# Attention with exponential blocks stationary, and SiLU made of exponentials and a logarithm, in a hybrid sparse-attention layer on eight cores

**Profiler page.** How to read it: one execution, slowest core, us unless ns; L and a number is a source line. 1 busy time by engine, 2 the same in 40 slices (tenths; PEclk the granted TensorE clock), 3 DMA queues, 4 the chain that set the end, 5 groups by cost and what they waited for, 6 DMA issues and landing times.

```text
span 2380.9 us, 37458 instructions; the slowest of 8 cores (2369.5 to 2380.9 us)
## 1 busy us (share of the span) xinstructions
PE 2094.2 (88%) x10652; PEld 988.7 (42%) x10652; DVE 1138.7 (48%) x2017; ACT 1331.4 (56%) x2770; POOL 266.0 (11%) x215
## 2 busy tenths in 40 slices
PE   0168979998989989999999989999999999959999
PEld 0145444444444444444444444444444444424444
DVE  5664031453636546364645656555655544471111
ACT  0146136677877676776767665777765666640000
POOL 0011110101010010101001010110111010041330
PEclk9979989999999999999999999999999999979999
DMA  9973431201111110111101021332333120056884
GB/s 279 330 249 109 120 92 36 65 23 43 45 34 38 39 49 24 43 45 45 45 21 45 23 59 41 112 99 85 105 104 85 36 71 19 1 177 157 218 227 141
DMA packets 252180, 213.14 MB, mean 90 GB/s; under 512 B 27345, under 2 KB 216145, under 8 KB 249937
## 3 DMA queue, kind: packets, MB, share of 16 engines
q1 hardware_dynamic: 238162, 189.77, 28.8%
q10 hardware_dynamic: 13824, 20.98, 2.4%
HBM read 185.55 MB, written 25.17 MB: 89 GB/s over the span
## 4 chain that ended last, share of the span: by engine, by line
PE 77%; ACT 8%; issue 6%; DVE 4%; DMA 3%; SPq 2%; ACTq 0%; POOL 0%; DVEq 0%; POOLq 0%
PE ps L1074 34%; PE ps L1186 9%; PE ps L1088 5%; PE ps L1115 5%; PE ps L1125 5%; PE ps L1136 5%; PE ps L1016 4%; PE ps L1116 4%; ACT P L658 2%; DMA hT<-w_ada 2%; PE ps L1097 2%; ACT M L701 1%; PE ps L1080 1%; ACT L658 1%; DVE RP L768 1%
## 5 line engine op out<-in xcount | busy, mean ns | idle before, releaser
L1074 PE MATMUL ps<-hT,W 128*128 128x512 bf16 x4096 | 970.4, 382 | 15.9 <-ACT RP L693 15.7
L658 ACT ACTIVATE P<-ps,small 128x128 bf16<-128x128 f32 (+2 forms) x1088 | 456.9, 478 | 313.1 <-PE ps L1088 157.0
L1074 PEld LDWEIGHTS ps<-hT,W 128*128 128x128 bf16 x4096 | 396.6, 98 | 482.1 <-issue 38.1
L701 ACT ACTIVATE M<-ps 128x512 bf16<-128x512 f32 (+3 forms) x640 | 320.1, 534 | 132.2 <-PE ps L1125 115.6
L530 POOL CAST W<-stg 128x1024 bf16<-128x1024 f32 (+1 forms) x150 | 178.6, 1217 | 1700.7 <-PE ps L1074 1456.5
L898 DVE TENSOR_TENSOR P<-P,mask 128x512 bf16<-128x512 bf16 (+1 forms) x320 | 212.6, 681 | 194.7 <-ACT P L658 193.6
L933 DVE TENSOR_SCALAR_CACHE_REDUCE M<-RI,small 128x384 uint8<-128x384 f32 (+7 forms) x196 | 282.5, 1474 | 0.5
L1115 PE MATMUL ps<-P,RP 128*128 128x512 bf16 (+3 forms) x640 | 226.0, 354 | 45.1 <-DVE P L898 19.1
L1125 PE MATMUL ps<-RI 128*128 128x512 bf16 (+3 forms) x640 | 216.6, 350 | 29.7 <-ACT bmT L733 19.1
L1088 PE MATMUL ps<-RP 128*128 128x512 bf16 (+3 forms) x640 | 224.1, 353 | 8.7 <-ACT P L658 2.1
L1136 PE MATMUL ps<-M,RI 128*128 128x512 bf16 (+3 forms) x640 | 215.6, 349 | 14.0 <-ACT M L701 10.1
(11 more groups left out here) (120 smaller groups left out, 2056.9 us busy)
## 6 DMA issues: line engine op xcount, KB each, us to landing
stg<-w_in SPq DMA_DIRECT2D x144, 512.0 KB, 4.6
hT<-w_ada SPq DMA_DIRECT2D x32, 1024.0 KB, 23.1
M<-w_ada SPq DMA_DIRECT2D x64, 256.0 KB, 2.8
stg<-w_out SPq DMA_DIRECT2D x32, 512.0 KB, 7.1
M<-x SPq DMA_DIRECT2D x64, 256.0 KB, 5.4
out<-mask ACTq DMA_DIRECT2D x64, 256.0 KB, 5.0
RI<-x SPq DMA_DIRECT2D x10, 1024.0 KB, 17.8
mask<-x SPq DMA_DIRECT2D x4, 1024.0 KB, 10.1
```

The source lines that it names most:

```text
L658: ins = e.activation(out=Pt[k % 4][:, lo:hi], in_=PS[n % 3][:, lo:hi], func=AF.Exp, bias=biasc[:, bcol:bcol + 1], scale=1.0)
L701: e.activation(out=rts[nl % 3][:, 0:cw], in_=PS[n % 3][:, 0:cw], func=AF.Relu).then_inc(*a_ring.up(n))
L1074: ins = e.matmul(out=bank, lhsT=W[r][:, dh, :], rhs=hT[:, dh, i * 512:(i + 1) * 512], start=(dh == 0), stop=(dh == 15))
```

**Old kernel.**

| | us |
|---|---|
| median of 3 runs | 2383.78 (2382.89 to 2384.32) |
| the profiled execution, its own time | 2382.47 |
| its span on the slowest core (0) | 2380.9 |
| spans of the eight cores | 2369.5 to 2380.9 |
| PE busy | 2094.2 (88%), 10652 matmuls |
| ACT busy | 1331.4 (56%) |
| DVE busy | 1138.7 (48%) |
| mean granted TensorE clock | 0.974 of 2.4 GHz |

**Task.**

```python
h = rms_norm(x, g_norm) * (1 + scale) + shift            # (2048, 2048) on each core
qa, ka, va, za, q_idx, k_idx, w_idx, qb, kb, vb, zb = split(h @ w_in)
# 16 heads of 128: 8 "a" (keys chosen by the indexer's top-k score), 8 "b" (top-3 past blocks + own block)
q, k = rms_norm(q, ...), rms_norm(k, ...)                # for each head
p = softmax(masked(q @ k.T / sqrt(128) - slope * dist))
y = (p @ v) * silu(z)
out = x + gate * (concat(y) @ w_out)
```

**Patch.**

1. **PV with the exponentials stationary.** For each 128-query block of a tile, the 128 x 128 block of Pt is loaded as weights and V with a column of ones beside it moves (129 columns), so that the result is query by feature and its 129th column is the denominator. Blocks 0 and 1 of a group j go to bank 6, blocks 2 and 3 to bank 7. The matmul with ones goes away.
2. **Y.** DVE takes the reciprocal of the two denominator columns of a half and does, for each of two blocks, one scalar_tensor_tensor (128 columns): output times reciprocal times silu, into yt. It is done in halves: Y(j, 0) after tile HALF_K[j], when blocks 0 and 1 are complete, and Y(j, 1) after LAST_K[j]. The steps D of ACT and the buffer sd2 go away.
3. **YT in place of VT.** y comes out token by feature and is transposed (four 128 x 128 blocks) at a later step YT(j), which ACT copies to its place. v no longer needs a transpose.
4. **Projection groups v and z** move W and have blocks of hT stationary: 64 matmuls of 128 columns instead of 16 of 512, in token by feature.
5. **SiLU** in three ACT instructions, exponential of -z, logarithm of 1 + that, exponential of minus that, all in sd, and a product with z by DVE from PSUM. A Z step for each group, straight after it.
6. The planner's costs and distances of attention change (PV 0.24 for 0.44; 0.5 and 1.0 around Y(j, 1) for 1.0, 1.5 and 3.0 around D and Y).

```diff
     for m, g in enumerate(GROUPS):
         yield 1.75, ("H", m, 0)
-        if 11 <= m <= 14:
-            yield 0.3, ("VT", m - 11)
...
         yield 1.75, ("H", m, 1)
-        if m in (9, 15):
-            yield 0.0, ("Z", m // 12)
+        if g[0] == "z":
+            yield 0.0, ("Z", int(g[1]))
...
-        yield 0.44 * w, ("PV", k)
+        yield 0.24 * w, ("PV", k)
+        if k == HALF_K[j]:
+            yield 0.0, ("Y", j, 0)
         if k == LAST_K[j]:
+            yield 0.5, None
+            yield 0.0, ("Y", j, 1)
             yield 1.0, None
-            yield 0.0, ("D", j)
-            yield 1.5, None
-            yield 0.0, ("Y", j)
-            if j < 3:
-                yield 3.0, None
+        if j and i == 2:
+            yield 0.25, ("YT", j - 1)
+    yield 2.0, None
+    yield 0.25, ("YT", 3)
...
             if g == "z":
-                return a_proj.at("z", pp, i)
+                return v_proj.at("z", pp, i)
... ACT
-                    elif s[0] == "D":
-                        e.activation(out=sd2, in_=den_ps, func=AF.Ln).then_inc(*a_den.up("ln", a, j))
-                        e.activation(out=sd2, in_=sd2, func=AF.Exp, scale=-1.0).then_inc(*a_den.up(a, j))
...
+                        if m == 0 and p:
+                            e.wait_ge(*v_proj.at("z", p - 1, 3))
...
-                            e.activation(out=szT[p % 2][:, tc * 512:(tc + 1) * 512], in_=PS[BANK[p, m]], func=AF.Silu).then_inc(*a_proj.up("z", p, tc))
+                        e.wait_ge(*t_proj.at(p, m))
+                        e.wait_ge(*(v_proj.at("z", p, tc - 1) if tc else v_norm.at(p, 7)))
+                        e.activation(out=sd, in_=PS[BANK[p, m]], func=AF.Exp, scale=-1.0).then_inc(*a_proj.up("exp", p, tc))
+                        e.wait_ge(*a_proj.at("exp", p, tc))
+                        e.activation(out=sd, in_=sd, func=AF.Ln, bias=1.0).then_inc(*a_proj.up("ln", p, tc))
+                        e.wait_ge(*a_proj.at("ln", p, tc))
+                        e.activation(out=sd, in_=sd, func=AF.Exp, scale=-1.0).then_inc(*a_proj.up("z", p, tc))
... DVE
-                        e.tensor_copy(out=vT[g % 2], in_=PS[BANK[p, m]]).then_inc(*v_proj.up("v", p, g))
+                        e.tensor_copy(out=Vv[par][:, 4 * g:4 * g + 4, 0:128],
+                                      in_=PS[BANK[p, m]].rearrange("p (b n) -> p b n", b=4)).then_inc(*v_proj.up("v", p, g))
+                    elif s[0] == "Z":
+                        e.wait_ge(*a_proj.at("z", p, tc))
+                        e.tensor_tensor(out=szt[par][:, tc * 512:(tc + 1) * 512], in0=PS[BANK[p, GROUPS.index("z%d" % tc)]], in1=sd,
+                                        op=ALU.mult).then_inc(*v_proj.up("z", p, tc))
...
-                        e.tensor_tensor(out=sd2, in0=sd2, in1=szT[a % 2][:, j * 512:(j + 1) * 512], op=ALU.mult).then_inc(*v_y.up("w", a, j))
-                        e.tensor_tensor(out=dst, in0=o_ps, in1=sd2, op=ALU.mult).then_inc(*v_y.up(a, j))
+                        e.wait_ge(*t_pv.at(a, HALF_K[j] + 2 * hf))
+                        e.reciprocal(out=rden[hf].unsqueeze(2), in_=o_half[hf][:, :, 128:129]).then_inc(*v_y.up("r", a, j, hf))
+                        for b in (2 * hf, 2 * hf + 1):
+                            tb = 4 * j + b
+                            e.scalar_tensor_tensor(out=yt[j % 2][:, b * 128:(b + 1) * 128], in0=o_half[hf][:, b % 2, 0:128], scalar=rden[hf][:, b % 2:b % 2 + 1],
+                                                   in1=szt[a % 2][:, tb * 128:(tb + 1) * 128], op0=ALU.mult, op1=ALU.mult).then_inc(*v_y.up(a, j, hf))
... PE
+                        if g in "vz":
+                            for b in (2 * hf, 2 * hf + 1):
+                                tb = 4 * i + b
+                                for dh in range(16):
+                                    ins = e.matmul(out=bank[:, b * 128:(b + 1) * 128], lhsT=hT[:, dh, tb * 128:(tb + 1) * 128], rhs=W[r][:, dh, :],
+                                                   start=(dh == 0), stop=(dh == 15))
...
-                        e.matmul(out=o_ps[:, c0:512], lhsT=Vv[a % 2][:, i, :], rhs=Pt[k % 4][:, c0:512], start=(i == 0), stop=(i == 4 * j + 3))
-                        e.matmul(out=den_ps[:, c0:512], lhsT=ones_bf, rhs=Pt[k % 4][:, c0:512], start=(i == 0),
-                                 stop=(i == 4 * j + 3)).then_inc(*t_pv.up(a, k))
+                        for b in range(c0 // 128, 4):
+                            if i == 0 and b % 2 == 0:
+                                if j:
+                                    e.wait_ge(*v_y.at(a, j - 1, b // 2))
+                            ins = e.matmul(out=o_half[b // 2][:, b % 2, 0:129], lhsT=Pt[k % 4][:, b * 128:(b + 1) * 128], rhs=Vv[a % 2][:, i, 0:129],
+                                           start=(i == 0 and b % 2 == 0), stop=(b % 2 == 1 and i == 4 * j + b))
+                        ins.then_inc(*t_pv.up(a, k))
```

More of the change, by code:

```diff
@@ L27 @@
 LAST_K = (3, 11, 23, 39)
+HALF_K = (1, 9, 21, 37)
+VW = 144
 SPAN = (128, 128, 256, 512, 512, 512, 512, 512)
@@ L246, in build_nc @@
         hT_t = sb("hT", [128, 16 * 2048], BF16)
-        RP_t = [sb("RP%d" % i, [128, 8192], BF16) for i in range(2)]
+        RP_t = [sb("RP%d" % i, [128, 6144 + 16 * VW], BF16) for i in range(2)]
         W_t = sb("W", [128, 8192], BF16)
@@ L322, in build_nc @@
         ksum = small[:, 374:382]
+        rden = [small[:, 430 + 2 * i:432 + 2 * i] for i in range(2)]
         scr = [dict(rmax=small[:, b:b + 1], rmin=small[:, b + 1:b + 2], w0=small[:, b + 2:b + 3], mid=small[:, b + 3:b + 4],
@@ L489, in sp @@
                         load_qi(tb)
-                    elif s[0] == "Y" and p <= 8:
-                        e.wait_ge(*v_y.at(p - 1, s[1]))
+                    elif s[0] == "YT" and p <= 8:
+                        e.wait_ge(*a_ring.at(RING[p, "YT", s[1]]))
                         e.dma_start(out=y_d[p - 1, :, s[1] * 512:(s[1] + 1) * 512], in_=yb[s[1]]).then_inc(*d_ys[s[1]].up(p - 1))
@@ L533, in pool @@
                 cast(n)
+            e.wait_ge(*t_mod.at("T", 3))
+            for par in range(2):
+                e.memset(Vv[par][:, :, 128:129], 1.0).then_inc(*p_const.up("vones"))
             e.wait_ge(*a_x.at("ss", 15))
@@ L1072, in pe @@
                                 e.wait_ge(*p_cast.at(9 + 4 * p + r, 1))
-                        for dh in range(8 * hf, 8 * hf + 8):
-                            ins = e.matmul(out=bank, lhsT=W[r][:, dh, :], rhs=hT[:, dh, i * 512:(i + 1) * 512], start=(dh == 0), stop=(dh == 15))
+                        if g in "vz":
[4 more added lines that the diff above has]
+                                                   start=(dh == 0), stop=(dh == 15))
+                        else:
+                            for dh in range(8 * hf, 8 * hf + 8):
+                                ins = e.matmul(out=bank, lhsT=W[r][:, dh, :], rhs=hT[:, dh, i * 512:(i + 1) * 512], start=(dh == 0), stop=(dh == 15))
                         if hf:
@@ L1137, in pe @@
                                  stop=(h == 15)).then_inc(*t_acc.up(nl))
-                    elif s[0] == "VT":
-                        g = s[1]
+                    elif s[0] == "YT":
+                        j = s[1]
                         n, bank = ring(p, *s)
-                        e.wait_ge(*v_proj.at("v", p, g))
-                        for i in range(4):
-                            ins = e.transpose(out=bank[:, i * 64:(i + 1) * 64].bitcast(BF16), in_=vT[g % 2][:, i * 128:(i + 1) * 128], identity=ident_bf)
+                        e.wait_ge(*v_y.at(a, j, 1))
+                        for b in range(4):
+                            ins = e.transpose(out=bank[:, b * 64:(b + 1) * 64].bitcast(BF16), in_=yt[j % 2][:, b * 128:(b + 1) * 128], identity=ident_bf)
                         ins.then_inc(*t_ring.up(n))
```

104 lines of the change are left out of this document (46 added, 58 removed).

**Effect.** Faster: a run takes 3.0% less time than it did.

The changed kernel takes 2307.4 us (median of 4 runs, 2301.84 to 2329.06) against 2383.3 before: the ratio is 0.9699, 95% interval 0.9671 to 0.9728, so 3.0% faster. The forecast was 2264, range 2235 to 2315. The direction and range held; 43 of the 120 us of the sum did not come.

A forecast was written before the change was run, and what follows sets the result against it. PE, 77% of the span, was taken to set the time. Savings of 55 us (iterations 1 to 7), 50 (8 to 15), 16 (16) and -1 (0), together 120 off 2382.5, gave 2262.5, as median 2264; range 2235 to 2315.

The forecast's parts named there:

- Price of the matmuls: A 128-column matmul with its own weight load takes 56 ns; v and z groups cost +1.1 us an iteration.
- loads that do not hide: Rival: in long runs of small matmuls each pair takes a load's 98 ns, 435 us more, 2699; chance 0.07.
- instructions that arrive late: Rival: instruction supply falls behind in v and z groups, costing 30 to 73 us, 2294 to 2337; chance 0.06.
- Whatever PE is spared there comes off the time, as long as no new wait appears: Iterations 9 to 15, PE 98% busy: saved PE work shortens the time; iterations 8 to 15 give 50 us.
- Y late behind VectorE's queue: Iterations 1 to 7: Y delayed by bisection steps on DVE, one place in four by 1 us, 7 us in all.
- ACT in iterations 1 to 7: Without ACT's long table-load and SiLU blocks, 20 of 28.6 us of PE's bank waits go in iterations 1 to 7.
- TensorE term: Iterations 1 to 7: 5.95 us of PE work saved in each, less 7 us for late Y.
- ACT and DVE keep iterations 1 to 7: Rival: bank or Y waits grow; 20 us instead of 55 there, 10 in iteration 16, 2305 total; chance 0.19.
- 2250 to 2285: The forecast's own interval for the whole kernel's time in us, inside the wider range; chance 0.58.
- Iteration 16: Shorter Y stalls give 11 us, lighter PV some 6; bounded by w_out casts before the output projection; 16 us taken.
- VectorE and ScalarE busy: Each iteration: ACT's work falls by 5 us net, DVE's grows by 4.3 us, hidden in both long stages.
- The signs that were named: Expected profile: iterations 9 to 15 about 78.5 us, 1 to 7 about 128.5, 16 about 49; no loop table load.

The follow-up runs named there:

- two tiles ahead: Changed kernel with score tiles issued two ahead of PV instead of one in iterations 1 to 8, three instead of two in 9 to 16: 2333.9 us.
- the flat plan: Changed kernel, planner costing each query group's last four tiles as full ones: 2306.2 us for iterations 9 to 16 only, 2319.9 us for all iterations.

**Why the forecast was 43 us too low.**

- **Price of the matmuls: right.** 55.6 ns in runs of 32; putting the groups back gives 1.0 us an iteration in 9 to 14 for 1.1. Both rivals about it (loads that do not hide, instructions that arrive late) did not occur: PE's idle time before v and z groups is 0.0 us. For 7040 more pairs of load and matmul the instruction queue moved 55 more packets, 128 pairs each, in time.
- **"Whatever PE is spared there comes off the time, as long as no new wait appears": this is the step that failed**, and the condition in it is where. Iterations 8 to 15 gave 27 of 50 us. With nothing but TensorE work taken out, 2.9 of 6.5 us an iteration come through in 9 to 14, and PV's wait for the mask product grows from 7.4 to 17.0. The 98% busy PE was no proof of slack in the chain: the work taken out lay between a score tile and its PV. The forecast treated that wait as fixed ("stays"). That lost cover is the cause is shown for some 14 of the 19 us that a pure saving loses; the runs that tried to give the cover back moved the wait to Y and gained nothing.
- **Y late behind VectorE's queue: named, and 7 us too many for this schedule.** The forecast put it in iterations 1 to 7, behind the bisection; no such wait is listed there in the changed kernel. The mechanism is real all the same: with two tiles ahead it took 15.6 us there, with the flat plan 8.7. The forecast called the late iterations covered by 3.3 us. That holds for the changed kernel as it is (2.2 us of waits for Y) but not when the mask chain is covered: then Y's wait is 22.6 us.
- **ACT in iterations 1 to 7: the size was right** (22.8 for 20), in the presence of the rest; alone it is 10.0. What was over-estimated is the TensorE term: 7 x 5.95 - 7 = 35 forecast, 17.7 measured without the new SiLU. The rival "ACT and DVE keep iterations 1 to 7" took 20 for this stage, and it gave 40.5. Its total of 2305 is the nearest of all, but by luck: its gain is 21 us too small in iterations 1 to 7, and 23 too large in 8 to 15, which it left at 50. The range held the result by the part that was made for this rival; the forecast's own 2250 to 2285 did not.
- **Iteration 16: the stalls were right, the bound was not.** 11.3 us of Y stalls went (forecast 11), and the waits for mask products took 13.5 in their place. PE's busy time fell by 3.6 us where some 6 were forecast, at a granted clock of 0.66 instead of 0.78. The forecast saw the GpSimd operations only as a limit for the output projection's start, not as what nearly doubles the mask products, though the trace of before already had them at 1083 ns.
- **VectorE and ScalarE busy:** ACT fell by 83.6 us over the kernel (forecast 16 x 5 = 80). DVE rose by 38.0 (forecast 16 x 4.3 = 69). Its new instructions are busy 78.0 + 44.3 + 21.0 = 143.3 us where the old ones were 52.7 + 44.2, so 46.4 more: reciprocals and products of Y were priced too dear, and two products in a row overlap (0.61 us for two of 0.346). The other 8 us are small differences and overlaps, not traced.
- **The signs that were named:** iterations 9 to 15 took 80.9 us each for 78.5, 1 to 7 130.7 for 128.5, iteration 16 61 for 49. The loop has no table load, no gap stands inside v and z groups, and ACT is at 71% in iterations 1 to 7. The granted clock fell in iteration 16, though PE's idle time there did not grow (30.7 to 30.3 us).

What stays open: whether the flat plan with more distance between Y(j, 1) and the next group's PV, or with the Z step moved from in front of Y, would bring the late iterations to their 78.5 us. Neither was run, nor was the flat plan with the old SiLU.

**What to carry to other kernels.**

A busy share of 98% says that an engine sets the time now, not that its work can be taken out one for one: ask of each instruction removed whether it lies between a request and its answer, and measure that by taking out only it. Where a wait is covered by moving a step, look at what stands behind that step on each in-order engine; here both plans that shortened the mask wait of the late iterations turned it into a wait for Y. And two edits that relieve different engines can be worth more together (40.5 us in iterations 1 to 7) than the sum of each by itself (17.7 + 10.0).

**What the runs showed of the hardware.**

- A load of 128x128 weights with its matmul of 128 columns runs at 55.6 ns at a granted clock of 1.00 (2.4 GHz) in runs of 32, about as four transposes did (0.057), though each load lasts 98 ns from start to end.
- VectorE's bf16 product with a uint8 mask, both in SBUF, 128x512, averages 1255 ns in a stage where GpSimd scales w_out and 689 with GpSimd held; alone none takes over 0.69 us, beside a GpSimd operation up to 2.83.
- After a stream of 124 pairs at 31 ns, TensorE stood 1.14 us with nothing to wait for the earlier trace rows; inside the v and z groups, at 56 ns a pair, it never did.
